# Turning the attention probabilities by a product with a diagonal of inverse row sums

## The chip, the core and the metric

The kernel runs on one core of a Trainium2 chip. The metric is device time in microseconds (us) of one execution, and the median over runs is compared. Engines: PE (TensorE; its weight loads are PEld), DVE (VectorE), ACT (ScalarE), POOL (GpSimd) and SP (SyncE, which issues the transfers here).

## What is computed

Two layers of a diffusion backbone over 256 latent and 256 context tokens of width 1024. Each layer mixes tokens (latent attention, Fourier mixing, gates, an output projection) and then channels (a dense SwiGLU in layer 0, eight experts in layer 1). The change touches only the attention:

```python
def attend(qn, qr, kn, kr, v):
    s = jnp.einsum('bqhd,bkhd->bhqk', qn, kn) + jnp.einsum('bqhr,bkr->bhqk', qr, kr)
    p = jax.nn.softmax(s.astype(jnp.float32) * SM_SCALE, axis=-1).astype(v.dtype)
    return jnp.einsum('bhqk,bkhd->bqhd', p, v)
```

There are 16 heads. Latent queries read all 512 keys. Context queries, which exist in layer 0 alone, read the 256 context keys. All of it is in float32.

## The kernel before

Every engine runs its own program in order and waits on semaphores. The function `merged_plan` writes the order of the attention once, as a list of steps, and each engine walks that list and does its own part of each step. The unit is a tile: one head, 128 queries, and 256 or 512 keys. Layer 0 has 64 tiles (32 of each width, in turns of four), layer 1 has 32, all with 512 keys. Four heads make a group, so there are four groups in a layer, of 16 tiles in layer 0 and 8 in layer 1.

For tile number i the steps are:

- `score(i)`: PE multiplies queries by keys into PSUM (one product of 256 or 512 columns, L1109). DVE takes the row maximum (L2231) and scales it (L2232). ACT takes the exponential into a buffer of `reg_p` (L1782), and the row sums with it.
- `norm(i-1)`: DVE inverts the row sums of the tile before (L2237). POOL multiplies the whole tile in `reg_p` by them, in place (L2661).
- `turn(i-2)`: PE transposes that tile into PSUM, in two or four pieces of 128 x 128 (L1119), after it has waited for POOL (`s_nrm`). ACT copies it to `p_t` (L1792).
- after every fourth turn `pv`: PE multiplies the values by four turned tiles (L1132).
- between them `fill`: PE makes queries, keys and values of the next group, in eight steps per group (L1079 to L1095), and ACT and DVE copy these out. The last group has none. `score` of a new group waits for the last fill's copy (ACT, L1773).

DVE meets the maximum of tile i ahead of the inverse of tile i-1. So `turn(i-1)` on PE waits, by way of POOL, for DVE to be done with `score(i)`. A product goes through the helper `mm` (L831), so the profile puts all of them on L835, while the transposes stand on L1119. In the last group DVE and POOL also split the first weights of the next stage (L2028 and L2638).

Of the kernel before, what the change touches and what calls it, by code (L numbers as in the profile page):

```python
# [24 lines left out]
F32 = mybir.dt.float32  # L25
# [4 lines left out]
P = 128  # L30
# [3 lines left out]
CTX = 256  # L34
NTOK = SEQ + CTX
# [310 lines left out]
def build(nc, w, out):  # L346
    ctx = ExitStack()
    with ctx:
        def sem(name):
            return ctx.enter_context(nc.semaphore(name))  # L350
# [25 lines left out]
        reg_p = ctx.enter_context(nc.sbuf_tensor("reg_p", [P, 3, 512], F32))  # L376
# [5 lines left out]
        c_act = ctx.enter_context(nc.sbuf_tensor("c_act", [P, KD, 32], F32))  # L382
        modcol = ctx.enter_context(nc.sbuf_tensor("modcol", [P, DEPTH, 4, KD, 2], F32))
        stat = ctx.enter_context(nc.sbuf_tensor("stat", [P, 80], F32))
        bn = stat[:, 0:12].rearrange("p (a b) -> p a b", a=2)
        ln_mv = stat[:, 12:20].rearrange("p (n a) -> p n a", a=2)
        ln_std = stat[:, 20:24]
        ln_rstd = stat[:, 24:28]
        s_top, s_neg, s_sum, s_inv = (stat[:, 28 + 4 * i:32 + 4 * i] for i in range(4))
        c_sigm = stat[:, 48:48 + 2 * KD]  # L390
        psum = ctx.enter_context(nc.psum_tensor("psum", [P, 8, 512], F32))

        ident = const[:, C_ID:C_ID + P]
# [161 lines left out]
        def job_counts(eng):  # L555


            eng.wait_ge(route_ready, 1)
            twos = eng.value_load(n_jobs_i[0:1, 0:1], min_val=1, max_val=3)
            ones = eng.value_load(n_jobs_i[0:1, 1:2], min_val=1, max_val=8)  # L560
            return twos, ones, eng.snap(twos + ones)
# [72 lines left out]
        t_mm, t_out = sem("t_mm"), sem("t_out")  # L634
# [35 lines left out]
        chunks = ring_chunks(w)  # L670
        n_static = len(chunks)
        index_of = {name: n for n, (name, _) in enumerate(chunks)}
        arrive = []
        per_slot = [0] * max(RING.values())
        for n, (_, dmas) in enumerate(chunks):
            per_slot[n % SLOTS] += 16 * len(dmas)
            arrive.append(per_slot[n % SLOTS])
# [53 lines left out]
        def act_fills(g, i):  # L731
            return 7 * g + sum(k != 4 for k in range(i + 1))

        def dve_fills(g, i):
            return 5 * g + sum(k in (1, 2, 3, 4, 5) for k in range(i + 1))
# [92 lines left out]
        def _(pe):  # L828
# [228 lines left out]
            def attention(l):  # L1057
                plan, tiles, units = plans[l]
# [40 lines left out]
                def score(c):  # L1099
                    u, g, h, _, s, qt = tiles[c]  # L1100

                    pe.wait_ge(fill_act, 28 * l + act_fills(g, 7))
                    pe.wait_ge(fill_dve, 20 * l + dve_fills(g, 7))
                    pe.wait_ge((kr_done, kr_copied)[g % 2], l + 1)
                    if c >= 2:
                        pe.wait_ge(s_exp, 64 * l + c - 1)
                    nk = CTX if s == 0 else NTOK
                    at_q = s * SEQ + qt * P
                    mm(psum[:, 2 + c % 2, 0:nk], q_t[0:QK, g % 2, h, at_q:at_q + P], k_t[0:QK, g % 2, h, 0:nk],  # L1109
                       start=True, stop=True, sig=s_mm)  # L1110

                def turn(c):
                    s = tiles[c][4]
                    pe.wait_ge(s_nrm, 64 * l + c + 1)
                    if c >= 2:
                        pe.wait_ge(t_out, 64 * l + c - 1)
                    nt = 2 if s == 0 else 4
                    for k in range(nt):
                        ins = pe.transpose(psum[:, 4 + c % 2, k * P:(k + 1) * P], reg_p[:, c % 3, k * P:(k + 1) * P],  # L1119
                                           ident)  # L1120
                    ins.then_inc(t_mm, 1)

                def pv(u):
                    g, pair, s = units[u]
# [11 lines left out]
                for step in plan:  # L1136
                    if step[0] == "fill":
                        fill(step[1], step[2])
                    elif step[0] == "score":
                        score(step[1])  # L1140
                    elif step[0] == "turn":
                        turn(step[1])
                    elif step[0] == "pv":
                        pv(step[1])
# [1485 lines left out]
        @block.gpsimd  # L2630
        def _(pool):
            def split_lo(q):

                n = split_list[q]
                pool.wait_ge(hi_ok, q + 1)
                size = sum(int(np.prod(shape)) for _, shape, _ in chunks[n][1])
                a = size * 3 // 4
                pool.tensor_tensor(w_lo[:, n % SLOTS, a:size], ring[:, n % SLOTS, a:size],  # L2638
                                   w_hi[:, q % HIS, a:size].bitcast(F32), ALU.subtract).then_inc(lo_pool, 1)

            for l in range(DEPTH):
                a = q0[l]
                pool.wait_ge(kr_sum, l + 1)
                for h in range(4):
                    ins = pool.tensor_copy(k_t[64:96, 1, h, :], k_rope[64:96, :])
                ins.then_inc(kr_copied, 1)
                plan, tiles, att = plans[l]
                q_m = splits_before[index_of[("ga", l, 0)]]
                for step in plan:
                    if step[0] == "fill" and step[2] == 4:  # L2650
                        g = step[1]
                        pool.wait_ge(fill_act, 28 * l + act_fills(g, 0))
                        if g >= 1:
                            pool.wait_ge(fill_dve, 20 * l + dve_fills(g - 1, 4))
                        pool.tensor_tensor(rope_a[:, a:NTOK], q_rope[:, a:NTOK], cos[:, a:NTOK], ALU.mult)\
                            .then_inc(rope_cos, 1)
                    elif step[0] == "norm":
                        c = step[1]
                        nk = CTX if tiles[c][4] == 0 else NTOK
                        pool.wait_ge(s_rec, 64 * l + c + 1)  # L2660
                        pool.tensor_scalar(reg_p[:, c % 3, 0:nk], reg_p[:, c % 3, 0:nk], s_inv[:, c % 4:c % 4 + 1],  # L2661
                                           1.0, ALU.mult, ALU.mult).then_inc(s_nrm, 1)
                        if len(tiles) - c in (9, 5, 1):
                            split_lo(q_m + 2 - (len(tiles) - c) // 4)
                for u, (kind, jj) in enumerate(MERGE):
                    if kind == "fo":
                        pool.wait_ge(g_mul, 16 * l + 8 + 2 * jj + 2)
                        for m in (2 * jj, 2 * jj + 1):
                            pool.tensor_tensor(merged[:, m, a:NTOK], gates[:, m, a:NTOK], gates[:, KD + m, a:NTOK],
                                               ALU.add).then_inc(m_done, 1)  # L2670
                    split_lo(q_m + u + HIS)
                split_lo(q_m + len(MERGE) + 3)
                if l == 0:
                    split_lo(q_ffn)
                    split_lo(q_ffn + 1)
                    for q in range(q_ffn + 2, q_end):
                        split_lo(q)
            twos, ones, total = job_counts(pool)

            def lows(two, g):  # L2680
                for t in range(JOB_CHUNKS):
                    slot = RING_AT[two][("e", t)] % RING[two]
                    pool.wait_ge(hi_ok, g * JOB_CHUNKS + (n_split + t + 1))
                    if two:
                        pool.wait_ge(second_mm, g * JOB_CHUNKS + (t + 1))
                    pool.tensor_tensor(lo_slot[slot][:, LO_DVE:SLOT], e_slot[slot][:, LO_DVE:SLOT],  # L2686
                                       w_hi[:, (n_split + t) % HIS, LO_DVE:SLOT].bitcast(F32), ALU.subtract)\
                        .then_inc(lo_pool, 1)

            with pool.Fori(0, twos) as g:  # L2690
                lows(True, g)
            with pool.Fori(0, ones) as i:
                lows(False, pool.snap(i + twos))
# [93 lines left out]
```

## Time and profile before

| | |
|---|---|
| median of 3 runs | 2322.19 us (2321.89 to 2324.41) |
| the profiled execution | 2319.48 us, of which the span of its instructions is 2317.6 us |
| busy share of the span | PE 90%, DVE 42%, ACT 32%, POOL 26% |
| mean granted clock of PE | 0.951 of full speed |
| attention of layer 0 | about 145 to 306 us of the span |
| attention of layer 1 | about 1020 to 1143 us of the span |

Busy time of PE is the time in which at least one product is under way. Products overlap, so the distance between two starts tells what a product costs, and the duration of one is longer. In the profile one float32 product of the program is two instructions, while one transpose is one instruction.

### The profile page before, as it was taken

The page shows a single profiled execution, that of the slowest core. Times are in us where ns is not written, and L with a number is a line of the kernel's source. Part 1 is how long each engine was busy: PE and PEld are TensorE (multiplying, and loading weights), DVE is VectorE, ACT ScalarE, POOL GpSimd, SP SyncE. Part 2 cuts the span into 40 slices and gives each one's busy share as a digit, 9 for nine tenths or more (in the row PEclk, how much of TensorE's full clock was granted, in tenths as well). Part 3 has the DMA queues.
Part 4 walks back from the last instruction along what each step waited for, and adds up shares of the span by engine and source line. Part 5 has one row for each costly group of instructions (what it writes and reads, how often), then busy time and mean ns, then how long its engine had stood idle before and what let it go on. Part 6 is the DMA issues. An engine that isn't in the chain of part 4 may idle for free.

```text
span 2317.6 us, 33019 instructions
## 1 busy us (share of the span) xinstructions
PE 2081.4 (90%) x13045; PEld 1426.2 (62%) x13045; DVE 963.1 (42%) x1446; ACT 743.9 (32%) x1003; POOL 595.3 (26%) x342
## 2 busy tenths in 40 slices
PE   6988889993999999988788589999999999999886
PEld 3454467772877778854576456666565666666654
DVE  2244531247122346744324654333443333445555
ACT  2035532233122234234433232233332222334442
POOL 0012322250022224112224013333212333233341
PEclk8999999995999999999899689999999999999997
DMA  7310115440245435411176068999968999989993
GB/s 272 95 41 21 35 48 189 146 160 20 92 151 194 146 127 187 157 41 37 37 236 236 23 263 338 404 400 418 386 262 330 395 397 422 388 324 409 419 421 145
DMA packets 156702, 510.64 MB, mean 220 GB/s; under 512 B 8428, under 2 KB 72044, under 8 KB 113412
## 3 DMA queue, kind: packets, MB, share of 16 engines
q1 hardware_dynamic: 156548, 508.50, 57.7%
q8 instruction: 108, 1.77, 0.3%
q14 instruction: 46, 0.38, 0.0%
HBM read 507.42 MB, written 1.05 MB: 219 GB/s over the span
## 4 chain that ended last, share of the span: by engine, by line
PE 73%; issue 8%; DVE 8%; POOL 5%; DMA 4%; ACT 2%; SPq 0%; DVEq 0%; POOLq 0%; ACTq 0%
PE psum L835 70%; POOL w_lo L2686 3%; POOL reg_p L2661 1%; PE psum L1119 1%; DMA ring<-in_w_mod 1%; DVE stat L2231 1%; DMA e_ring<-in_experts 1%; DVE reg_q L2224 1%; DMA ring<-in_w_ao 1%; ACT w_hi L1608 1%; DMA ring<-in_w_out 0%; DMA ring<-in_w_in 0%; DVE w_lo L2028 0%; PE psum L1508 0%; PE psum L926 0%
## 5 line engine op out<-in xcount | busy, mean ns | idle before, releaser
L2686 POOL TENSOR_TENSOR w_lo<-e_ring,w_hi 128x512 fp32r<-128x512 f32 x92 | 215.9, 2348 | 535.3 <-PE psum L835 334.8
L2638 POOL TENSOR_TENSOR w_lo<-ring,w_hi 128x512 fp32r<-128x512 f32 (+1 forms) x84 | 197.3, 2350 | 579.6 <-ACT w_hi L1608 579.5
L835 PE MATMUL psum<-e_ring,reg_q 128*32 128x128 f32 (+3 forms) x4272 | 304.0, 333 | 11.6 <-DVE reg_q L2555 3.3
L2028 DVE TENSOR_TENSOR w_lo<-ring,w_hi 128x1536 fp32r<-128x1536 f32 (+1 forms) x84 | 152.3, 1818 | 351.9 <-ACT w_hi L1608 351.8
L1608 ACT ACTIVATE w_hi<-ring 128x2048 fp32r<-128x2048 f32 (+1 forms) x84 | 153.6, 1831 | 361.2 <-DMA ring<-in_w_in 80.7
L835 PEld LDWEIGHTS psum<-e_ring,reg_q 128*32 128x32 f32 (+1 forms) x4272 | 182.5, 120 | 117.6 <-issue 65.5
L2028 DVE TENSOR_TENSOR w_lo<-e_ring,w_hi 128x1536 fp32r<-128x1536 f32 x92 | 172.3, 1877 | 156.3 <-PE psum L835 134.8
L1932 ACT ACTIVATE w_hi<-e_ring 128x2048 fp32r<-128x2048 f32 x92 | 175.8, 1911 | 175.4 <-DMA e_ring<-in_experts 167.2
L835 PE MATMUL psum<-h_hi,w_hi 128*128 128x512 f32 x352 | 140.3, 398 | 5.5 <-issue 5.5
L835 PE MATMUL psum<-reg_q 96*128 96x512 f32 (+4 forms) x300 | 127.1, 550 | 18.7 <-ACT reg_v L1773 10.1
L835 PE MATMUL psum<-e_more,reg_q 128*64 128x256 f32 (+3 forms) x1328 | 140.4, 401 | 0.0
L835 PE MATMUL psum<-w_hi,xg_hi 128*128 128x512 f32 x336 | 136.5, 406 | 3.4 <-ACT w_hi L1932 3.2
L835 PE MATMUL psum<-h_lo,w_hi 128*128 128x512 f32 x352 | 138.0, 392 | 0.0
L835 PE MATMUL psum<-h_hi,w_lo 128*128 128x512 f32 x352 | 138.0, 392 | 0.0
L835 PE MATMUL psum<-w_hi,xg_lo 128*128 128x512 f32 x336 | 133.5, 397 | 1.8 <-issue 1.8
L2686 POOL TENSOR_TENSOR w_lo_more<-e_more,w_hi 128x512 fp32r<-128x512 f32 x34 | 76.1, 2238 | 177.4 <-PE psum L835 154.4
L2661 POOL TENSOR_SCALAR reg_p<-reg_p,stat 128x512 f32<-128x512 f32 (+1 forms) x96 | 68.1, 709 | 196.4 <-DVE stat L2237 196.4
L1932 ACT ACTIVATE w_hi<-e_more 128x2048 fp32r<-128x2048 f32 x34 | 65.1, 1914 | 161.5 <-DMA e_more<-in_experts 143.4
L835 PE MATMUL psum<-g_hi,w_hi 128*128 128x512 f32 (+1 forms) x256 | 89.6, 350 | 9.6 <-issue 3.8
L2231 DVE TENSOR_REDUCE stat<-psum 128x1 f32<-128x512 f32 (+1 forms) x96 | 57.8, 602 | 96.7 <-PE psum L835 95.3
L835 PEld LDWEIGHTS psum<-e_more,reg_q 128*64 128x64 f32 (+1 forms) x1328 | 61.5, 122 | 56.7 <-issue 39.2
L835 PE MATMUL psum<-h_t,ring 128*128 128x512 f32 (+2 forms) x256 | 93.1, 525 | 3.0 <-ACT h_t L1666 2.4
(306 smaller groups left out, 3702.4 us busy)
## 6 DMA issues: line engine op xcount, KB each, us to landing
e_ring<-in_experts SPq DMA_DIRECT2D x240, 1024.0 KB, 9.8
e_more<-in_experts SPq DMA_DIRECT2D x96, 1024.0 KB, 9.6
ring<-in_w_mod SPq DMA_DIRECT2D x48, 1024.0 KB, 8.5
ring<-in_w_in SPq DMA_DIRECT2D x22, 1024.0 KB, 5.3
ring<-in_w_ff_down SPq DMA_DIRECT2D x22, 1024.0 KB, 5.0
ring<-in_w_ff_gate SPq DMA_DIRECT2D x11, 1024.0 KB, 5.4
ring<-in_w_ff_up SPq DMA_DIRECT2D x11, 1024.0 KB, 5.7
ring<-in_w_ao SPq DMA_DIRECT2D x8, 1024.0 KB, 5.5
```

Source lines behind the costliest of these rows:

```text
L835: ins = pe.matmul(o, lhs, rhs, start=start, stop=stop, **kw)
L1119: ins = pe.transpose(psum[:, 4 + c % 2, k * P:(k + 1) * P], reg_p[:, c % 3, k * P:(k + 1) * P], ident)
L1608: act.activation(w_hi[:, q % HIS, 0:size], ring[:, n % SLOTS, 0:size], ACT.Copy).then_inc(hi_ok, 1)
L1932: act.activation(w_hi[:, (n_split + t) % HIS, :], e_slot[slot], ACT.Copy).then_inc(hi_ok, 1)
L2028: return dve.tensor_tensor(dst, src, hi.bitcast(F32), ALU.subtract)
L2224: ins = dve.tensor_tensor(q_t[64:96, g % 2, h, a:NTOK], rope_a[rows, a:NTOK], rope_b[rows, a:NTOK], ALU.add)
L2231: link(dve.reduce_max(s_top[:, c % 4:c % 4 + 1], psum[:, 2 + c % 2, 0:nk], AX.X))
L2638: pool.tensor_tensor(w_lo[:, n % SLOTS, a:size], ring[:, n % SLOTS, a:size], w_hi[:, q % HIS, a:size].bitcast(F32), ALU.subtract).then_inc ...
L2661: pool.tensor_scalar(reg_p[:, c % 3, 0:nk], reg_p[:, c % 3, 0:nk], s_inv[:, c % 4:c % 4 + 1], 1.0, ALU.mult, ALU.mult).then_inc(s_nrm, 1)
L2686: pool.tensor_tensor(lo_slot[slot][:, LO_DVE:SLOT], e_slot[slot][:, LO_DVE:SLOT], w_hi[:, (n_split + t) % HIS, LO_DVE:SLOT].bitcast(F32), ...
```

## The change

POOL no longer scales the tile. It scales the 128 x 128 identity by the inverse row sums, into one of three new buffers `p_inv`, which gives a diagonal matrix. PE no longer transposes the tile against the identity, but multiplies it, as stationary operand, by that diagonal, as an ordinary float32 product through `mm`. The result in PSUM is the tile turned and normalised, as before. POOL has one more wait, for the turn of the tile that last used the buffer (three tiles before). The order of steps on every engine is as it was.

```diff
+        p_inv = ctx.enter_context(nc.sbuf_tensor("p_inv", [P, 3, P], F32))
...
                     for k in range(nt):
-                        ins = pe.transpose(psum[:, 4 + c % 2, k * P:(k + 1) * P], reg_p[:, c % 3, k * P:(k + 1) * P],
-                                           ident)
-                    ins.then_inc(t_mm, 1)
+                        mm(psum[:, 4 + c % 2, k * P:(k + 1) * P], reg_p[:, c % 3, k * P:(k + 1) * P], p_inv[:, c % 3, :],
+                           start=True, stop=True, sig=t_mm if k == nt - 1 else None)
...
                         c = step[1]
-                        nk = CTX if tiles[c][4] == 0 else NTOK
                         pool.wait_ge(s_rec, 64 * l + c + 1)
-                        pool.tensor_scalar(reg_p[:, c % 3, 0:nk], reg_p[:, c % 3, 0:nk], s_inv[:, c % 4:c % 4 + 1],
+                        if c >= 3:
+
+                            pool.wait_ge(t_mm, 64 * l + c - 2)
+                        pool.tensor_scalar(p_inv[:, c % 3, :], ident, s_inv[:, c % 4:c % 4 + 1],
                                            1.0, ALU.mult, ALU.mult).then_inc(s_nrm, 1)
```

## Rows read from the trace of the kernel before

**Rows 1.** The page: its head, and the chain that ended last, by engine

```profile
span 2317.6 us, 33019 instructions
PE 73%; issue 8%; DVE 8%; POOL 5%; DMA 4%; ACT 2%; SPq 0%; DVEq 0%; POOLq 0%; ACTq 0%
```

**Rows 2.** Stretches of the attention: busy PE, PEld, DVE, ACT, POOL (instructions), clock, DMA

```profile
145.00:306.00 161.00, 131.30 (x598) 70.94 (x598) 80.62 (x241) 89.53 (x223) 49.04 (x70) 0.97 0.09 27
1020.00:1143.00 123.00, 99.72 (x420) 56.84 (x422) 55.73 (x146) 61.50 (x132) 34.79 (x42) 0.90 0.12 35
185.40:226.03 40.63, 34.93 (x155) 18.74 (x155) 19.99 (x61) 20.56 (x55) 10.58 (x17) 0.96 0.09 27
1085.09:1112.56 27.47, 23.58 (x107) 13.63 (x107) 12.23 (x35) 14.74 (x32) 6.23 (x9) 0.94 0.13 39
```

**Rows 3.** Instruction groups by form: busy us, mean ns; idle before, releasers

```profile
L1119 PE MATMUL psum<-const,reg_p 128*128 128x128 f32 x320 | 55.3, 289 | 35.9 <-POOL reg_p L2661 35.2
L2661 POOL TENSOR_SCALAR reg_p<-reg_p,stat 128x512 f32<-128x512 f32 x64 | 51.4, 803 | 130.0 <-DVE stat L2237 130.0
L2661 POOL TENSOR_SCALAR reg_p<-reg_p,stat 128x256 f32<-128x256 f32 x32 | 16.7, 522 | 66.4 <-DVE stat L2237 66.4
```

**Rows 4.** Timeline of PE, layer 0: start, us, instruction, count, idle before

```profile
185.94 0.60 PE L1119 MATMUL psum<-const,reg_p 128*128 128x128 f32 x4
186.38 0.60 PE L835 MATMUL psum<-reg_q 96*128 96x256 f32 x2
187.66 0.66 PE L1119 MATMUL psum<-const,reg_p 128*128 128x128 f32 x4 [0.69 <-POOL reg_p L2661]
...
195.84 0.38 PE L1119 MATMUL psum<-const,reg_p 128*128 128x128 f32 x2
196.06 1.02 PE L835 MATMUL psum<-reg_q 96*128 96x512 f32 x2
197.61 0.44 PE L1119 MATMUL psum<-const,reg_p 128*128 128x128 f32 x2 [0.53 <-POOL reg_p L2661]
...
213.13 0.51 PE L1119 MATMUL psum<-const,reg_p 128*128 128x128 f32 x2 [1.72 <-POOL reg_p L2661]
...
226.03 0.70 PE L835 MATMUL psum<-reg_q 96*128 96x256 f32 x2 [1.45 <-ACT reg_v L1773]
```

**Rows 5.** Timeline of PE, a gather in layer 1's experts

```profile
2278.63 3.73 PE L835 MATMUL psum<-reg_q,reg_a 128*128 128x128 f32 x32
2282.12 1.16 PE L835 MATMUL psum<-w_lo,at_hi 128*128 128x512 f32 x4
```

**Rows 6.** Timeline of POOL, layer 0, ahead of the turns at 187.66 and 197.61

```profile
186.92 0.69 POOL L2661 TENSOR_SCALAR reg_p<-reg_p,stat 128x512 f32<-128x512 f32 x1 [2.50 <-DVE stat L2237]
...
197.08 0.48 POOL L2661 TENSOR_SCALAR reg_p<-reg_p,stat 128x256 f32<-128x256 f32 x1 [2.59 <-DVE stat L2237]
```

**Rows 7.** Timeline of PE, layer 1: the same sixteen products at either clock

```profile
1076.81 3.60 PE L835 MATMUL psum<-reg_q,reg_v 128*64 128x256 f32 x16
...
1090.91 1.95 PE L835 MATMUL psum<-reg_q,reg_v 128*64 128x256 f32 x16
...
1103.71 0.66 PE L1119 MATMUL psum<-const,reg_p 128*128 128x128 f32 x4 [1.90 <-POOL reg_p L2661]
```

**Rows 8.** Busy time of PE by stretch of 4 us, and the granted clock

```profile
171.00:175.00 4.00, 2.27 (x14) 1.00 0.00 0
...
211.00:215.00 4.00, 2.28 (x6) 0.80 0.00 0
1100.00:1104.00 4.00, 2.10 (x8) 1.00 0.01 2
1104.00:1108.00 4.00, 4.00 (x21) 0.57 0.00 0
```

**Rows 9.** Timelines of DVE and POOL, last tile of layer 1

```profile
1136.52 1.74 DVE L2028 TENSOR_TENSOR w_lo<-ring,w_hi 128x1536 fp32r<-128x1536 f32 x1
1136.69 2.12 POOL L2661 TENSOR_SCALAR reg_p<-reg_p,stat 128x512 f32<-128x512 f32 x1 [0.25 <-DVE stat L2237]
```

## The prediction

> **What bounds the kernel now.** I start at the head of the page and at the chain that ended last: 73% of the span of 2317.6 us is PE [rows 1]. The change lives in two stretches, the attention of layer 0 (161 us) and of layer 1 (123 us), 284 us or 12% of the span, so nothing else can move much. The stretches [rows 2] give PE 131.3 and 99.7 us busy of them, ACT, the next, 89.5 and 61.5, POOL only 49.0 and 34.8. PE is nearest to the bound, but stands idle in 53 us. The instruction groups [rows 3] tell why: ahead of the turns PE was idle 35.9 us, 35.2 of them ended by POOL's scaling. POOL in turn idled 196 us for DVE's reciprocal. So the scaling is one short link of a chain: score, maximum, reciprocal, POOL, turn. In steps where PE has a fill or a value product between, that chain is hidden behind PE; in the others PE waits for its end. Both terms of this change sit there: PE's work grows, POOL's link shrinks.
>
> **PE grows.** Without a wait, a turn of four pieces costs PE 0.44 us (185.94 to 186.38) and one of two 0.22 (195.84 to 196.06) [rows 4]: 0.11 us a piece. What a float32 product with 128 x 128 weights and 128 columns costs is shown by a gather: 32 instructions from 2278.63 to 2282.12, which is 3.49 / 32 = 0.109 us each [rows 5]. A product of the program is two of these, 0.218 us. So a piece doubles: a turn of four grows by 0.43 us, one of two by 0.22. There are 64 of the one and 32 of the other [rows 3]: 64 x 0.43 + 32 x 0.22 = 34.6 us more PE work. The weights of a piece are loaded twice; the gather's 0.109 holds this already.
>
> The Trainium skill (TensorE: Matmul & The Clock Gate, Terms) gives the transpose mode as 4 times faster than a product in float32, and Perfetto Trace Analysis (Transposes) wants a transpose for a turn and no ordinary product: both speak against the change. By a factor of 4 a piece would go from 0.11 to 0.44 us and the growth would be 3 x 34.6 = 104 us. By the rows the factor is 2.
>
> **POOL shrinks.** It takes 0.69 us for 512 columns and 0.48 for 256 where DVE is not in its way [rows 6]. No row has 128 columns. The straight line through both gives 0.48 - 0.21 / 2 = 0.37 us. Bounds: 0.48 (no faster than 256 columns) and about 0.16 (0.37 less one more step of 0.21, far below any fixed cost the two show). I take 0.37: the saving is 0.32 us behind a wide tile and 0.11 behind a narrow one. The new wait of POOL, for the turn three tiles before, costs nothing: ACT's exponential of the same tile already waits for that turn, and POOL's op comes after it. If it did bind, POOL's later work (the product for the rotary queries, L2655, and the weight splits, L2638) would queue behind it.
>
> **How much of the growth lands on the path.** Turn(i-1) waits for POOL, which waits for DVE's maximum of score(i). Between score(i) and that turn PE does turn(i-2) and score(i+1). So a turn that waits starts as late as score(i) was, less POOL's saving; the growth of the turn between is swallowed by the wait. Such a place absorbs growth plus saving, at most its own wait. At 197.61 the score ahead of it, of 512 columns, took four times the 0.218, so 0.87 us from 196.06; the wait was 0.68, and it absorbs 0.22 + 0.11 = 0.33. At 187.66 the score, of 256 columns, took 0.44 from 186.38, the wait was 0.84, and it absorbs 0.43 + 0.32 = 0.75 [rows 4]. A turn with no wait absorbs nothing.
> - One group of layer 0 (185.40 to 226.03): growth 8 x 0.43 + 8 x 0.22 = 5.2. It has five such places: two wide (0.75 each) and three narrow (0.33 each, those at 197.61, 213.13 and one between 213 and 226 of the same form as 197.61), 2.5 us. The last turn ahead of the next group is swallowed whole, 0.43, since score at 226.03 waited for ACT's value copy [rows 4]. Net 5.2 - 2.9 = +2.3 us; three such groups +6.9.
> - One group of layer 1 (1085.09 to 1112.56): growth 8 x 0.43 = 3.4. The long wait of 1.90 at 1103.71 [rows 7], behind DVE's rotary adds, swallows two turns' growth and the saving, about 1.2; two short ones 0.3 each; the group's end 0.43. Net +1.2; three groups +3.6.
> - The last group of a layer has no fills, so almost every turn waits and absorbs. There DVE's weight split stretches POOL's op to 2.12 us [rows 9]; it will now be about 1.80. Layer 0 keeps some +0.7 of its 5.2. Layer 1, part of it at the lower clock, keeps +2.3 of 3.4.
>
> Sum 6.9 + 3.6 + 0.7 + 2.3 = +13.5 us. After the attention comes the merge, with its first weights loaded ahead; it shifts rigidly. (All of the growth could be absorbed only if each wait of the 35.2 us met the growth, which they do not.)
>
> **The clock.** It is the one term with a minus. In layer 1 the sixteen value products take 1.95 us at 1090.91 but 3.60 at 1076.81 [rows 7]: full clock and the half level, 1.2 GHz. Ahead of the slow ones PE had idled: 2.10 us busy in 1100 to 1104, then a granted clock of 0.57; in layer 0 the same, 2.28 busy and 0.80 [rows 8]. The mean is 0.90 in the attention of layer 1 and 0.97 in layer 0 [rows 2]. From these, seven slow spells fall into the two stretches' inside (two in layer 0, five in layer 1), each worth 3.60 - 1.95 = 1.65 us. After the change the wait of 1.90 us, which each of three groups of layer 1 has [rows 7], loses the 1.2 it absorbs and shrinks to 0.7; that of 1.72 in layer 0 [rows 4] loses 0.33 and shrinks to 1.4. I count 2 of the 3 as gone, one of the two in layer 0 as half gone, and half of one in the last group: 3.3 less spells, 5.4 us back.
>
> **Sum.** +13.5 - 5.4 = +8.1 us on the profiled execution's 2319.5 (span 2317.6 and 1.9 around it). The median of the runs shown is 2322.2, 2.7 above it; on the median the forecast is 2330.3 us.
>
> **Rivals.**
> - *No clock comes back.* The idle is still long enough in every place. For it: of two stretches of layer 0 with the same 2.27 and 2.28 us busy one kept its clock and one lost it [rows 8], so the busy time alone does not tell. Then +13.5, and with POOL at 0.48 instead of 0.37 in some 30 waiting turns +3: up to +17, 2336 to 2339 us.
> - *The clock gives all of it back, and more (faster).* PE is fuller in both stretches and never drops: 7 x 1.65 = 11.6 us back, leaving +1.9; with POOL's op at the low bound of 0.16, 30 x 0.21 = 6.3 us more, 2317.8 us. It decides from the point at which clock and POOL together return over 13.5 us, and reaches "faster" by 4.6 only above 18.1, so nearly everything must come together. With the clock alone it ends within 0.2%.
> - *The waits absorb nothing:* the turns that grow are those that PE was not waiting for, and DVE's queue shifts with PE. Then +34.6, 2357 us. Against it: 197.61 and 213.13 show PE idle up to POOL's end.
> - *The product is no dearer than the transpose.* Then only the saving of POOL is left, some 30 waits by 0.1 to 0.3: about -6 us, 2316 us. The gather [rows 5] excludes it, unless its two instructions are not what this product becomes.
>
> **How the numbers follow.** Forecast (partial return of the clock, +3 to +12) 0.45; no clock back (+12 to +18) 0.27; near full return of the clock (-4.6 to +3) 0.15; faster by over 4.6 us 0.10, of which 0.02 is the cheap product; nothing absorbed 0.03. The bound of 0.2% (4.6 us) is about what a measurement of this kernel can tell from no change. Slower: 0.27 + 0.03 + most of the forecast's share, 0.38, is 0.68; within: 0.15 + 0.07 = 0.22; faster 0.10. The range runs from 2320 (clock nearly all back) to 2340 (none back and POOL at its upper bound), and leaves out a little under 2 in 10.
>
> **What the profile after must show.** The turn group as products between `reg_p` and `p_inv`, 640 instructions at 0.11 us, twice as long between starts (0.87 and 0.44 us). POOL's op at 0.37 us, 1.8 where DVE splits. PE's idle for POOL well under 35.2 us, about 10. Attention of layer 0 longer by 7 to 8 us, of layer 1 by 0 to 6, with fewer slices under full clock. What would make me wrong: a product that costs other than two instructions of 0.11, a POOL op far from 0.37, or slow spells that come or go elsewhere.

## The result, and the profile after

The changed kernel takes 2316.61 us (median of 20 runs, 2310.51 to 2324.60) against 2322.08 us of the kernel before (20 runs on the same chip, 2316.21 to 2327.48). The ratio is 0.9976, with a 95% interval of 0.9965 to 0.9986: faster by 0.24%, 5.5 us. The forecast was 2330.3 us, slower, with a range that began at 2320; the kernel became faster.

The two profiled executions don't show this difference: their spans are 2317.6 and 2317.9 us. That of before took 2319.5 us, 2.6 below the median of its 20 runs, and that of after 2319.75, 3.1 above its own. Differences of a few us between two executions are therefore not read from whole spans here, but group by group. First the head of the page after, and its chain that ended last, to be read beside [rows 1]:

```profile
span 2317.9 us, 33749 instructions
PE 68%; issue 15%; DVE 5%; POOL 5%; DMA 3%; ACT 2%; SPq 0%; POOLq 0%; DVEq 0%; ACTq 0%
```

PE has 68% of the chain instead of 73%, and 15% instead of 8% is put down to issue, which is time in which the engine on the chain waited for nothing that the profile shows. No other engine gained a share: the bound is still PE.

The instruction groups that answer to [rows 3]: busy us, mean ns, idle time before and what ended it. Below them the operations that write the diagonals, with min, median and max in ns.

```profile
L836 PE MATMUL psum<-p_inv,reg_p 128*128 128x128 f32 x640 | 90.8, 280 | 17.1 <-POOL p_inv L2663 16.8
L2663 POOL TENSOR_SCALAR p_inv<-const,stat 128x128 f32<-128x128 f32 x96 | 44.2, 461 | 221.9 <-DVE stat L2237 221.9
...
L2663 POOL TENSOR_SCALAR p_inv<-const,stat x96: 362/371/1802, 152.2 to 1137.2; 128x128 f32<-128x128 f32 x96
```

The turn is now 640 product instructions, twice the 320 before. POOL's operation takes 0.371 us (the median), and 1.802 us at most, as in the last tile of layer 1, where DVE's weight split runs beside it. PE's idle time for POOL fell from 35.2 to 16.8 us. The timeline of PE shows a turn as it runs (start, us, count, idle before), first in layer 0, then in layer 1:

```profile
188.71 1.06 PE L836 MATMUL psum<-p_inv,reg_p 128*128 128x128 f32 x8
189.60 0.60 PE L836 MATMUL psum<-reg_q 96*128 96x256 f32 x2
...
196.21 0.61 PE L836 MATMUL psum<-p_inv,reg_p 128*128 128x128 f32 x4
196.66 1.88 PE L836 MATMUL psum<-lat_q,ring 128*128 128x512 f32 x4
...
217.67 0.71 PE L836 MATMUL psum<-p_inv,reg_p 128*128 128x128 f32 x4 [1.39 <-POOL p_inv L2663]
218.22 1.02 PE L836 MATMUL psum<-lat_kv,ring 128*128 128x512 f32 x2
...
1107.04 1.16 PE L836 MATMUL psum<-p_inv,reg_p 128*128 128x128 f32 x8 [0.66 <-POOL p_inv L2663]
1108.13 1.95 PE L836 MATMUL psum<-reg_q,reg_v 128*64 128x256 f32 x16
```

From start to start a turn of four pieces takes 0.89 us and one of two 0.45, against 0.44 and 0.22 in [rows 4]. The wait of 1.72 us in layer 0 is 1.39 now, the one of 1.90 us in layer 1 [rows 7] is 0.66. What follows them runs at the full clock: the two products of `lat_kv` at 218.22 and the sixteen value products at 1108.13. In the timeline of PE before, the same ones ran at the half level:

```profile
213.44 1.92 PE L835 MATMUL psum<-lat_kv,ring 128*128 128x512 f32 x2
...
1104.30 3.59 PE L835 MATMUL psum<-reg_q,reg_v 128*64 128x256 f32 x16
```

Now the stretches from one group's first score to the next one's: the four groups of layer 0, what follows up to the first product of `h_hi` and `w_hi`, then the four groups of layer 1. Columns: the stretch, its us, PE busy (instructions), granted clock, DMA share, GB/s. Before:

```profile
149.43:185.40 35.97, 30.28 (x130) 1.00 0.10 30
185.40:226.03 40.63, 34.93 (x155) 0.96 0.09 27
226.03:266.39 40.36, 34.92 (x155) 0.96 0.09 27
266.39:308.33 41.94, 29.79 (x153) 0.93 0.08 26
308.33:574.23 265.90, 227.81 (x1036) 0.91 0.35 119
1033.42:1057.60 24.18, 20.62 (x82) 0.93 0.15 43
1057.60:1085.09 27.49, 23.60 (x107) 0.94 0.13 39
1085.09:1112.56 27.47, 23.58 (x107) 0.94 0.13 39
1112.56:1145.57 33.01, 24.32 (x105) 0.79 0.10 32
```

After:

```profile
149.98:188.17 38.19, 34.83 (x170) 1.00 0.10 28
188.17:229.77 41.60, 38.61 (x202) 1.00 0.09 27
229.77:271.38 41.61, 38.61 (x203) 1.00 0.09 26
271.38:313.97 42.59, 35.82 (x208) 0.96 0.08 26
313.97:577.96 263.99, 225.90 (x1037) 0.92 0.36 120
1037.26:1060.30 23.04, 21.38 (x107) 1.00 0.15 46
1060.30:1087.53 27.23, 25.45 (x139) 1.00 0.13 39
1087.53:1114.75 27.22, 25.44 (x138) 1.00 0.14 40
1114.75:1144.08 29.33, 23.25 (x145) 1.00 0.11 36
```

Seven of the eight groups run at a granted clock of 1.00 after the change, one of eight did before. Layer 0 grew by 5.1 us (158.9 to 164.0), layer 1 shrank by 5.3 (112.15 to 106.82), and the stretch behind layer 0 lost 1.9. The last group of layer 1 alone lost 3.7 us: its clock had been 0.79. Each layer of the kernel before also ended with 10.2 us at the half level. (A drop below is a spell at this level.)

```profile
302.10:312.30 10.20, 7.76 (x26) 0.50 0.00 0
1138.40:1148.60 10.20, 7.83 (x34) 0.50 0.01 2
```

### The profile page after: what moved, and what is told of

Its sections match the earlier page's. It is cut to its first block, busy times and chain, and to the rows that moved or that the text cites. A ratio compares the mean times of both kernels' runs of the same rounds, so it can differ in the third digit from the quotient of the medians.

```text
span 2317.9 us, 33749 instructions
## 1 busy us (share of the span) xinstructions
PE 2107.2 (91%) x13365; PEld 1466.8 (63%) x13365; DVE 963.1 (42%) x1446; ACT 744.4 (32%) x1003; POOL 569.6 (25%) x342
## 4 chain that ended last, share of the span: by engine, by line
PE 68%; issue 15%; DVE 5%; POOL 5%; DMA 3%; ACT 2%; SPq 0%; POOLq 0%; DVEq 0%; ACTq 0%
PE psum L836 67%; POOL w_lo L2688 3%; POOL p_inv L2663 2%; DMA ring<-in_w_mod 1%; ACT w_hi L1608 1%; DMA ring<-in_w_ao 0%; DMA e_ring<-in_experts 0%; DMA ring<-in_w_in 0%; DMA ring<-in_w_out 0%; PE psum L1508 0%; PE psum L927 0%; DVE w_lo L2028 0%; DMA e_more<-in_experts 0%; DVE x_res L2085 0%; DVE reg_r L2084 0%
## 5 line engine op out<-in xcount | busy, mean ns | idle before, releaser
L836 PEld LDWEIGHTS psum<-p_inv,reg_p 128*128 128x128 f32 x640 | 83.3, 191 | 60.3 <-POOL p_inv L2663 41.1
L836 PE MATMUL psum<-p_inv,reg_p 128*128 128x128 f32 x640 | 90.8, 280 | 17.1 <-POOL p_inv L2663 16.8
L2663 POOL TENSOR_SCALAR p_inv<-const,stat 128x128 f32<-128x128 f32 x96 | 44.2, 461 | 221.9 <-DVE stat L2237 221.9
```

Of the source, the lines that this page charges most:

```text
L836: ins = pe.matmul(o, lhs, rhs, start=start, stop=stop, **kw)
L2663: pool.tensor_scalar(p_inv[:, c % 3, :], ident, s_inv[:, c % 4:c % 4 + 1], 1.0, ALU.mult, ALU.mult).then_inc(s_nrm, 1)
```

## Experiments

Each kernel was timed in 5 rounds beside the kernel before on the same chip, but for the two repeats. Line numbers shift by a few between the kernels.

**1. The shorter link alone.** The diagonal is made as in the change, but the turn stays a transpose against `ident`, so the probabilities are not normalised and the result is wrong. It serves for the time alone. Against the change:

```diff
-    mm(psum[...], reg_p[...], p_inv[:, c % 3, :], ...)
+    ins = pe.transpose(psum[...], reg_p[...], ident)
```

> The diagonal is made by POOL as in the change, and the turn waits for it, but the turn is the old transpose against the identity (so the probabilities are not normalised). This is POOL's saving alone: 0.32 us behind a wide tile, 0.11 behind a narrow one, no growth of PE. Theory 1 (POOL's link is on the chain in some 30 to 40 turns, and the half-rate spells of PE depend on how long PE idles): 36 waits by 0.1 to 0.32 us are 8 us, and some of the seven spells go, 0 to 5 us: 8 to 13 us under before, granted clock a little above before's. Theory 2 (the gain of the change is POOL's saving, the clock plays no part): the gain is larger than the 5.5 us of the change by all that PE's growth costs there, so 8 to 19 us, at the same clock as before.

Measured: 2308.23 us against 2321.56, ratio 0.9940 [0.9922, 0.9958], so 13.3 us faster. One group of each layer, in the columns of the stretches above:

```profile
223.10:261.09 37.99, 33.01 (x154) 1.00 0.09 28
1047.24:1072.29 25.05, 21.79 (x106) 1.00 0.15 43
```

Beside the 39.19 and 25.90 us of such groups with POOL's whole scaling at the same clock (experiment 5), the shorter link is worth 1.2 and 0.85 us per group. The total doesn't separate the two theories: 13.3 us is at the upper end of the one (8 to 13) and inside the other (8 to 19), and the median clock of its six runs is 0.9535 against 0.950.

This run also shows that the length of a wait alone doesn't decide on the clock. In each of the first three groups of layer 1 PE waits 1.57 or 1.58 us ahead of the same turn. In the second group the sixteen value products behind it take 1.95 us, in the third 3.39 us (and 2.86 us in the first):

```profile
1064.91 0.66 PE L1120 MATMUL psum<-const,reg_p 128*128 128x128 f32 x4 [1.58 <-POOL p_inv L2664]
1065.67 1.95 PE L836 MATMUL psum<-reg_q,reg_v 128*64 128x256 f32 x16
...
1089.96 0.66 PE L1120 MATMUL psum<-const,reg_p 128*128 128x128 f32 x4 [1.58 <-POOL p_inv L2664]
1090.72 3.39 PE L836 MATMUL psum<-reg_q,reg_v 128*64 128x256 f32 x16
```

**2. The product alone.** POOL scales the tile as before, and PE turns it by a product with `ident`.

```diff
-    ins = pe.transpose(psum[...], reg_p[...], ident)
+    mm(psum[...], reg_p[...], ident, ...)
```

> POOL scales the tile in place as before, but PE turns it by an ordinary float32 product with the identity. This is PE's growth alone, 34.6 us of work. Without POOL's saving less is absorbed: the sum without the clock is +13.5 + 8 = some +21 us. Theory 1: PE idles less, the spells of half clock go as in the change, 13 to 19 us back: +2 to +8 us, and the mean granted clock is as high as in the change (0.960) and above before's (0.951). Theory 2 (no part for the clock): +21 us at an unchanged clock.

Measured: 2324.14 us, ratio 1.0016 [1.0004, 1.0028], and a median clock of 0.959: PE's work grows by the forecast's 34.6 us and the kernel by 2.6. That is theory 1; without a part for the clock it should have been +21.

**3. The same work as transposes.** The kernel before with each piece transposed twice.

```diff
+    for _ in range(2):
         ins = pe.transpose(psum[...], reg_p[...], ident)
```

> As before, but each 128 x 128 piece is transposed twice in a row into the same place, so PE is as long at a turn as in the product version (0.22 us a piece) with transposes alone. Theory 1a (only the time counts in which PE does nothing): the same as with products, +2 to +8 us, clock 0.960. Theory 1b (a product keeps the clock up and a transpose does not): the spells stay, +15 to +21 us, clock at or under before's 0.951.

Measured: 2323.56 us, ratio 1.0011 [1.0000, 1.0022]. The median clock is 0.959, as in experiment 2, so theory 1a holds: it hardly matters (0.6 us of 2324) whether PE fills the time with products or with transposes. One group of each layer, product (first fence) and doubled transpose (second), in the columns of the stretches above:

```profile
231.49:274.05 42.56, 38.69 (x203) 1.00 0.09 26
1068.16:1096.35 28.19, 25.45 (x138) 1.00 0.13 38
```

```profile
230.74:272.94 42.20, 38.26 (x202) 1.00 0.09 25
1064.49:1092.50 28.01, 25.22 (x138) 1.00 0.13 38
```

**4. The diagonal made by DVE,** directly behind its reciprocal. POOL's operation and its two waits are gone.

```diff
     dve.reciprocal(s_inv[...], s_sum[...]).then_inc(s_rec, 1)
+    dve.wait_ge(s_rec, 64 * l + c + 1)
+    dve.tensor_scalar(p_inv[:, c % 3, :], ident, s_inv[...], 1.0, ALU.mult, ALU.mult).then_inc(s_nrm, 1)
-    pool.tensor_scalar(p_inv[...], ...)
```

> As the change, but DVE makes the diagonal right behind its reciprocal, and POOL has no part in the chain. A 128 x 128 op in DVE should take about 0.15 to 0.2 us in place of POOL's 0.37, one hop between engines of some 0.1 us goes, and the 1.43 us by which DVE's weight splits stretch POOL's op in six places go. DVE is then busier by 96 x 0.2 = 19 us, and its next maximum starts later by it, which gives part back. Theory 1: some 30 waits by 0.15 and six by 1.4 on the chain, less what DVE's queue takes: 5 to 12 us under the change, so 2304 to 2312 us. Rival: DVE's queue is what the waits end on, and the 0.2 us in front of each maximum takes it all: the same time as the change within 3 us.

Measured: 2308.89 us against 2321.56, ratio 0.9942 [0.9924, 0.9960]. That is 12.7 us under the kernel before and, each against its own baseline, 7.2 under the change (12.7 - 5.5), within the 5 to 12 of theory 1. DVE's operation takes 0.29 us, longer than the 0.15 to 0.2 expected. PE's idle time ahead of the turns, in the instruction group:

```profile
L836 PE MATMUL psum<-p_inv,reg_p 128*128 128x128 f32 x640 | 89.8, 279 | 10.7 <-DVE p_inv L2239 9.8
```

**5. Nothing but idle work.** The kernel before, with 12 transposes of `ident`, whose result nobody reads, ahead of the wait in seven turns of each layer in which PE had waited long.

```diff
+    if c in ((9, 25, 41, 55, 59, 62, 63), (4, 12, 20, 23, 27, 30, 31))[l]:
+        for k in range(12):
+            pe.transpose(psum[:, 4 + c % 2, ...], ident, ident)
     pe.wait_ge(s_nrm, 64 * l + c + 1)
```

> The kernel before, unchanged but for fourteen turns, those ahead of which PE waited for POOL for 1.2 to 1.9 us. There PE first makes 12 idle transposes of the constant identity (1.3 us) into the bank that the turn will overwrite, and only then waits for POOL. Nothing else moves: POOL scales the tile, the turn is a transpose. Theory 1 (the gain is clock that PE loses by idling in these waits): the work hides in the waits, the seven spells at half clock go, 10 us and what follows the end of the attention: 8 to 14 us under before, granted clock 0.955 to 0.960. Theory 2 (the clock plays no part, the products or POOL's op do): no gain, 0 to +4 us.

Measured: 2308.61 us against 2321.80, ratio 0.9943 [0.9931, 0.9956]: 13.2 us faster with no useful work taken away. So filling these waits is worth that much, and it comes by way of the clock: the groups that had drops and now run at 1.00 are 1.4 to 1.6 us shorter each, and the last of layer 1 is 4.25 shorter. Some of its stretches (all of its groups are in the table further down):

```profile
184.91:224.10 39.19, 34.41 (x166) 1.00 0.09 28
...
307.08:571.09 264.01, 225.92 (x1037) 0.92 0.35 120
1052.26:1078.16 25.90, 23.19 (x119) 1.00 0.14 41
...
1104.06:1132.82 28.76, 24.15 (x152) 1.00 0.12 38
```

Its groups at 1.00 are the kernel before without slow spells, and so the measure for what product and link cost by themselves. (The same group of layer 0 takes 39.24 us in number 10 below, at 1.00 and without idle transposes.)

Not all drops are gone. In this execution the gain is in layer 1 (112.15 to 103.11 us) and hardly in layer 0 (158.90 to 158.34), and the merge behind layer 1 is longer (126.74 us, against 122.64 before). The third and the last group of layer 0 still lose their clock, at another place, just behind the seam between two groups. There PE waits for ACT's value copy and then for POOL, and the four products of `lat_q`, which take 1.88 us at full clock, take 3.21:

```profile
224.10 0.70 PE L835 MATMUL psum<-reg_q 96*128 96x256 f32 x2 [1.45 <-ACT reg_v L1776]
...
226.46 1.03 PE L1122 MATMUL psum<-const,reg_p 128*128 128x128 f32 x4 [0.78 <-POOL reg_p L2664]
227.28 3.21 PE L835 MATMUL psum<-lat_q,ring 128*128 128x512 f32 x4
```

**6. Idle transposes and the diagonal on DVE.**

```diff
+    if c in ((9, 25, 41, 56, 60, 62), ())[l]:
+        for k in range(8):
+            pe.transpose(psum[:, 4 + c % 2, ...], ident, ident)
```

> As the version with the diagonal on DVE, with 8 idle transposes of the constant identity (0.86 us) ahead of the six waits of 0.9 to 1.25 us that it still has in layer 0. Its clock in the attention is already 0.99 and 1.00 in its profile, so theory 1 leaves little: 0 to 3 us under it, 2306 to 2309 us. If the clock is lost there in other executions than the profiled one, more.

Measured: 2309.20 us, ratio 0.9941 [0.9929, 0.9953], the same as experiments 4 and 5. The two gains don't add up: with its PE fuller, the kernel with the diagonal on DVE already holds the clock in seven of its eight groups.

**7 and 8. Both kernels once more,** unchanged, one execution each.

> The kernel before once more, for a second profile. Its first had an attention of 158.9 and 112.2 us, with clocks of 0.96 and 0.89. Theory 1: another execution has its spells elsewhere but about as many, 271 us plus or minus 4 for both layers, clock 0.945 to 0.955.

> The changed kernel once more, for a second profile. Its first had an attention of 164.0 and 106.8 us at clocks of 0.99 and 1.00, and its whole time was 3 us above its median. Theory 1: the attention is the same within 2 us, since no spell is left there that could come or go, and the missing 3 us are in the spells of the merge and the experts.

Measured: 2322.47 and 2316.49 us, with mean granted clocks of 0.950 and 0.960. The groups are in the table below. The last group of a layer is the one that differs between executions of one kernel: 41.94 and 44.66 us (before, layer 0), 29.33 and 31.50 us (after, layer 1). The drops inside the groups of the kernel before were not elsewhere, as expected, but in the same places, and two more came in the last group of layer 0. The attention after stayed within 2 us in sum (270.8 and 271.7), but the expectation that no drop could come there any more missed: one came at the end of layer 1. The stretch behind layer 0 takes 263.98 us in the second profile of before and 264.17 in that of after, so the 1.9 us seen in the first pair is a drop that may fall on either side of its border. The experts, from about 1353 us on, which the change doesn't touch, differ by 7 us between these two executions (968.0 and 961.0) and by 0.3 between the first two.

**9 and 10. Each link where it is shorter.** POOL scales and PE transposes in the first three quarters of the tiles; in the last quarter DVE makes the diagonal and PE multiplies. Number 9 has idle transposes in the three first groups of each layer, number 10 has none.

```diff
+    if c >= len(tiles) * 3 // 4:   # else as before
...
+        dve.tensor_scalar(p_inv[:, c % 3, :], ident, s_inv[...], ...).then_inc(s_nrm, 1)
...
+    if c in ((9, 25, 41), (4, 12, 20))[l]:   # number 9 only
+        for k in range(12):
+            pe.transpose(psum[:, 4 + c % 2, ...], ident, ident)
```

> The scaling of the tile by POOL and the turn by transposes for the first three quarters of each layer's tiles, with 12 idle transposes in the one long wait of each group; the diagonal made by DVE and the turn as a product in the last quarter only. The theory (product costs 2.4 us per group of layer 0 and 1.3 us per group of layer 1 where PE is the bound, but in the last group the shorter link is worth more than the product costs, above all where DVE's split would stretch POOL's operation from 0.69 to 2.12 us) expects the group times of the kernel with idle transposes for the first three groups (36.2, 39.2, 39 to 41 us; 22.6, 25.9, 25.9 us) and those of the kernel with the diagonal on DVE for the last (39.6 and 26.8 us). Against the 42.1 and 28.8 us of the kernel with idle transposes that is 4.4 us less, so about 2304 us, 17 us below the kernel before. The rival (what the last group wins is lost later, since the merge behind it waits for its own first weights) expects no more than the idle transposes alone, 2308 to 2309 us.

> The same without any idle transpose. The clock theory expects the slow spells of the kernel before in the first three groups to stay (1.2 to 1.6 us per group that has the wait of 1.7 to 1.9 us: two of layer 0, three of layer 1, about 7.4 us), so 7 to 8 us more than the version with idle transposes, about 2312 us, and granted clock below 1.00 in those groups of layer 1 while the last group keeps it. The rival (the idle transposes bring nothing beyond what the faster last group brings) expects the two versions within 2 us of each other.

Measured: 2308.28 us (ratio 0.9940 [0.9927, 0.9953]) and 2315.78 us (0.9972 [0.9960, 0.9984]). The idle transposes are worth 7.5 us, as expected (7 to 8). Two of the first three groups of layer 1, number 9 first and then number 10:

```profile
1033.02:1055.56 22.54, 20.27 (x94) 1.00 0.16 47
1055.56:1081.47 25.91, 23.20 (x119) 1.00 0.14 41
```

```profile
1032.81:1057.06 24.25, 20.57 (x83) 0.93 0.15 44
1057.06:1084.64 27.58, 23.49 (x106) 0.94 0.13 39
```

With 12 idle instructions more, each group of layer 1 is 1.6 to 1.7 us shorter. In layer 0, where two such gains were expected, the profiled pair shows none: its three groups are the same within 0.3 us. The last group of layer 1, which was to keep its clock in number 10, lost it (28.95 us at 0.94 against 27.36). So the total was met by other parts than expected. The total of number 9 missed: 2304 was expected. The last group of layer 1 fell to 27.36 us, near the 26.8 expected, but that of layer 0 stayed at 42.36 instead of 39.6, and the first group took 38.34 instead of 36.2 at a clock of 0.94. So the mixture is no better than the idle transposes alone. Both also have a drop behind the seam ahead of layer 0's last group; without one it would take about 40.7 us (an estimate, with 1.6 for the drop), still above 39.6. Why is not shown.

Group times in us, from first score to first score (the last one to the first product of the merge), with the granted clock where it isn't 1.00:

| kernel | layer 0: 1st | 2nd | 3rd | last | layer 1: 1st | 2nd | 3rd | last |
|---|---|---|---|---|---|---|---|---|
| before | 35.97 | 40.63 (.96) | 40.36 (.96) | 41.94 (.93) | 24.18 (.93) | 27.49 (.94) | 27.47 (.94) | 33.01 (.79) |
| before, once more | 35.99 | 40.57 (.96) | 40.17 (.96) | 44.66 (.85) | 24.19 (.93) | 27.49 (.94) | 27.48 (.94) | 32.90 (.79) |
| before, with idle transposes | 36.17 | 39.19 | 40.88 (.96) | 42.10 (.96) | 22.55 | 25.90 | 25.90 | 28.76 |
| after | 38.19 | 41.60 | 41.61 | 42.59 (.96) | 23.04 | 27.23 | 27.22 | 29.33 |
| after, once more | 38.19 | 41.60 | 41.60 | 41.31 | 23.05 | 27.23 | 27.24 | 31.50 (.89) |
| diagonal on DVE | 40.17 (.95) | 40.89 | 40.89 | 39.60 | 22.42 | 26.52 | 26.52 | 26.83 |
| number 9 | 38.34 (.94) | 39.22 | 40.67 (.96) | 42.36 (.96) | 22.54 | 25.91 | 25.91 | 27.36 |
| number 10 | 38.63 (.94) | 39.24 | 40.70 (.96) | 42.33 (.96) | 24.25 (.93) | 27.58 (.94) | 27.55 (.94) | 28.95 (.94) |

## Why the prediction was wrong, step by step

- **PE grows: held.** A piece takes 0.22 us from start to start (0.89 / 4), forecast 0.218. By the Trainium skill (TensorE: Matmul & The Clock Gate, Terms), the factor would have been 4 and not 2; the rows after show 2. The rule of the Trainium skill (Perfetto Trace Analysis, Transposes), a transpose and no product for a turn, holds for the step by itself (number 2 is 2.6 us slower), yet the kernel with products and a shorter link is faster.
- **POOL shrinks: held.** 0.371 us (forecast 0.37), and 1.802 where DVE splits (forecast 1.80).
- **How much of the growth lands: held within the groups, high at the ends.** At full clock, a group of layer 0 grew from 39.19 to 41.60, by 2.4 (forecast 2.3), and one of layer 1 from 25.90 to 27.23, by 1.3 (forecast 1.2). The two parts can be told apart in layer 0: the product alone brings the group to 42.56 (+3.4 of its 5.2), and the shorter link takes 1.0 off again. The first group of layer 1 grew by 0.5 instead of 1.2. The last group of layer 1 grew by 0.6 (28.76 to 29.33) instead of 2.3. That of layer 0 has no undisturbed partner; taking one spell of 1.6 off 42.10 (an estimate, from the spells of layer 1), it grew by about 0.8 to 41.31 (forecast 0.7). The sum is 2.2 + 2.4 + 2.4 + 0.8 + 0.5 + 1.3 + 1.3 + 0.6 = 11.5 us, where 13.5 was forecast. PE's idle time for POOL is 16.8 us and not about 10, since the waits of the last groups remained.
- **The clock: the step that failed.** That PE gets clock back where its waits shrink was right, the size of the term was not: -5.4 was forecast, and the groups show two and a half times that, -13.6. The forecast counted seven drops inside the two layers and took 7 x 1.65 = 11.6 us as all that could come back. It left out the two longest stretches at the half level, 10.2 us each, which end the layers (302 to 312 and 1138 to 1149 us). (Its sum also has a slip: 2 + 0.5 + 0.5 is 3.0 spells and not 3.3, so -4.95 us.) In the three groups of layer 1 with the wait of 1.90, the forecast took 2 of 3 spells as gone; all went, at 1.6 us each (24.18 - 22.55, 27.49 - 25.90, 27.47 - 25.90: 4.8). In layer 0 it took half of one out of two; both went (40.63 and 40.36 against 39.19: 2.6), though the wait only shrank from 1.72 to 1.39 us, as forecast. For the last group of layer 1 it counted half a spell, 0.8; 4.25 came back (33.01 - 28.76), the largest item: before, two drops lay in it, and its last 7 us ran at the half level. In the second pair less of it came back, 32.90 against 31.50 in place of 33.01 against 29.33. And the stretch behind layer 0, which was to shift rigidly, had begun at the half level: 265.90 to 263.99, 1.9, in this pair of executions and not in the second. Together 13.6 us. Against 11.5 us of growth that gives -2.1 us for the pair of profiled executions; in fact the sum of the eight groups and of the stretch behind differs by -2.15 us, and in the second pair by -1.5 (537.4 and 535.9).
- **Where the forecast and the median still part.** 11.5 us of growth and 5.5 us faster would want 17 us from the clock. Some 13.6 are placed. The granted clock has a median of 0.950 in 49 runs of the kernel before and of 0.959 in the 20 runs after, so the profiled pair (0.951 and 0.956) shows little more than half of the difference. Where the rest comes back stays open. It may lie in the last groups, whose drops come and go (44.66 against 41.94), or behind the attention: in the second pair the experts are 7 us shorter after the change, in the first 0.3 longer.
- **The rivals.** The one in which the clock gives it all back is nearest to what happened, although single drops stayed; faster had a chance of 0.10. It was priced at 11.6 us at most from the clock, and so was faster only with a POOL operation of 0.16 us. Both the ceiling of 11.6 and the growth of 13.5 were off. That no clock comes back, and that the waits absorb nothing, are refuted by the group times. The cheap product is refuted by 0.89 us per turn.
- **What the profile was to show.** Layer 0 was to be longer by 7 to 8 us and is by 5.1, layer 1 by 0 to 6 and is shorter by 5.3: it grew by 3.7 at full clock (forecast 5.9) and got 9.0 back from the clock. There was to be less time under full clock, and seven of the eight groups ran at 1.00.

What would have told beforehand: the mean clocks in [rows 2], 0.97 over 161 us and 0.90 over 123 us, stand for 0.03 x 161 + 0.10 x 123 = 17.1 us of full-clock time, while the seven counted drops make 11.6. That is an upper estimate, since PE idles in part of the slow time, but it says that the count was short. In layer 1 each of the three drops follows directly on the one long wait of its group, and the forecast's own working shortened that wait from 1.90 to 0.7. How surely a shorter wait keeps the clock could not be read from the rows: the first group of layer 0 kept it behind a wait of 1.73 us (174.20, in the stretch 171 to 175 of [rows 8]), the second lost it behind 1.72, and experiment 1 has both outcomes behind 1.58. That all drops inside the first three groups went is therefore more than the rows promised.

## What to carry to other kernels

Where PE is the bound and its clock falls behind waits, work added ahead of or into these waits can cost less than nothing: price the added work and the clock separately, group by group at full clock, count how many of the slow stretches follow the very wait that the change shortens, and check the count against the mean clock of the whole stretch. Before anything is restructured, idle transposes in the long waits show in one run what the clock is worth; here that was 13.2 us of 2321.8 for a few lines, with some drops left. The diagonal of inverse row sums was better made by the engine that had just computed them: 7.2 us less than with POOL between. How much of that is the shorter operation, the hand-over or DVE's weight split beside POOL is not told apart.

## What the runs showed of the hardware

- A single wait can cost the granted clock: with PE idle for 1.90 us ahead of a turn the next sixteen products took 3.59 us, and with 0.66 us idle they took 1.95. The length of the wait doesn't settle it alone: behind 1.58 us the same sixteen took 1.95 in one group and 3.39 in another (experiment 1), and in experiment 5 the clock fell behind two waits of 1.45 and 0.78 us.
- Transposes keep the clock as products do: the doubled transposes held 1.00 in the groups shown, the idle ones raised the first three groups of layer 1 from 0.93 or 0.94 to 1.00 (numbers 10 and 9), with nothing else changed. The Trainium skill (TensorE: Matmul & The Clock Gate, Part 4: PE-mode transpose) states the opposite, that the full clock doesn't engage for the transpose mode; the runs here, with float32 transposes, decide against it.
- POOL's time for this operation over 128 partitions grows by far less than its columns: 0.371 us for 128 columns, 0.48 for 256 and 0.69 for 512 [rows 6]. DVE makes the same diagonal in 0.29 us, 0.32 in the mean of 96 (the timeline of DVE in experiment 4):

```profile
191.83 0.29 DVE L2239 TENSOR_SCALAR p_inv<-const,stat 128x128 f32<-128x128 f32 x1
```

- Beside DVE's weight split of 1.74 us, POOL's operation of 128 columns took 1.80 us, so 1.43 more than alone, just as that of 512 columns had taken 2.12 instead of 0.69 [rows 9]. The delay is the same for both sizes.
